# Raw rows to the transposes, a seventh row buffer, and a convolution on GpSimd

## What was changed

- Tile 0's first projection and both tiles' expert queries take transposes of the raw rows of x. The gains are applied where the transposes are taken out of PSUM (`mix_g`, new columns `ffn_g`), and the factor of the root mean square where the products are taken out of PSUM.
- SyncE waits for the constants before the first weight unit.
- A seventh row buffer lies in the half of `hrow` that the other tile doesn't use, for gathers 24 to 227 and from 256 on.
- Tile 0's convolution is on GpSimd, two instructions for each tap, between gathers.
- The output sums of tile 0's last layer are taken after the transposes of the next pass; those of its first layer are mixed with rows from a share of 0.92 on.
- In the attention groups of kind "mla" two gate units, not one, come ahead of the transposes.

```diff
-BUF = [n % 5 if n < 15 else (n - 10) % NB for n in range(2 * TT * SLOTS)]
+def allowed(n):
+    return list(range(NB - 1)) + ([NB - 1] if n >= 15 else []) + ([NB] if 24 <= n < 228 or n >= 256 else [])
+BUF = []
+for _n in range(2 * TT * SLOTS):
+    BUF.append(min(allowed(_n), key=lambda b: max([m for m in range(_n) if BUF[m] == b], default=b - NB - 1)))
...
-            o += [(name, g, 0) for name in ("q", "r", "k", "v")] + gate[:1] + prev + gate[1:]
+            o += [(name, g, 0) for name in ("q", "r", "k", "v")] + gate[:2] + prev + gate[2:]
...
+        def row_buf(n):
+            b = BUF[n]
+            return rows[:, b, :] if b < NB else hrow[:, 1 - n // (2 * SLOTS), :]
@@ VectorE @@
                 while peer["n"] < peer["lo"] + round((peer["hi"] - peer["lo"]) * f):
                     slot()
-                    if conv["k"] is not None:
-                        conv_tap(conv["l"], conv["k"])
-                        conv["k"] = conv["k"] + 1 if conv["k"] < TAPS - 1 else None
...
-            def add_out(t, alpha):
+            def add_out(t, alpha, between=None):
                 for d in range(4):
+                    if between is not None:
+                        mix(between + 0.02 * d)
                     seen["bank"] += 1
...
-                if t == 0:
-                    norm_x0()
                 take_xT(split, "mix_g")
...
-                        link(V.tensor_tensor(gate, psP[:, c % 2, :], bgrow[:, 512 * m:512 * (m + 1)], ALU.add))
+                        link(V.scalar_tensor_tensor(out=gate, in0=psP[:, c % 2, :], scalar=rsx[:, 0:1], in1=bgrow[:, 512 * m:512 * (m + 1)],
+                                                    op0=ALU.mult, op1=ALU.add))
...
+                take_xT(split, "ffn_g", (0, 1))
                 dve.wait_ge(ssx_ready, t + 1)
                 link(V.tensor_reduce(ssum[:, t:t + 1], ssx, AX, ALU.add))
                 dve.sem_inc(ssum_ready, 1)
+                take_xT(split, "ffn_g", (2, 3))
...
-                    V.scalar_tensor_tensor(out=hrow[:, t, w], in0=x_sb[:, t, w], scalar=rsx[:, t:t + 1], in1=grow[t][:, w],
-                                           op0=ALU.mult, op1=ALU.mult).then_inc(h2_ready, 1)
-                take_xT(split, "copy")
+                    own.add(V.scalar_tensor_tensor(out=hrow[:, t, w], in0=x_sb[:, t, w], scalar=rsh[:, t:t + 1], in1=grow[t][:, w],
+                                                   op0=ALU.mult, op1=ALU.mult))
...
+                if r == 3:
+                    add_out(0, 0.0)
+                    layer_end(1, 0, 2)
                 mix(early[0])
...
-                    if t == 0 and g == 0:
-                        conv.update(k=0, l=l)
...
-                mix(1.0)
-                add_out(t, ALPHA if l == 0 else 0.0)
+                if r == 1:
+                    add_out(t, ALPHA, 0.92)
+                    mix(1.0)
+                    layer_end(l, t, r)
+                elif r == 2:
+                    mix(1.0)
+                else:
+                    add_out(t, ALPHA if l == 0 else 0.0)
+                    layer_end(l, t, r)
@@ GpSimd @@
+            steps = iter([(l, k) for l in range(LAYERS2) for k in range(2 * TAPS)])
             for n in range(4 * SLOTS):
                 gather(n)
+                m = n - 2 * SLOTS
+                for _ in range(1 if 24 <= m < 86 else 2 if 174 <= m < 190 else 1 if 190 <= m < 220 else 0):
+                    l, k = next(steps)
+                    conv(l, 0, k)
@@ SyncE @@
             sp.dma_start(x_sb[:, 0, :], a["x"][:, 0, :]).then_inc(x_in, 16)
+            sp.wait_ge(k_in, 32)
@@ ScalarE @@
                 take_xT(split, "mix_g")
                 if t == 0:
+                    norm_x(0)
                     startup_end()
+                by = {} if t else {"scale": rsx[:, 0:1]}
...
-                        A((q_raw, k_raw)[i % 2], taken(("e", t, "pq", i)), ACT.Copy).then_inc(chunk_taken, 1)
+                        A((q_raw, k_raw)[i % 2], taken(("e", t, "pq", i)), ACT.Copy, scale=rsh[:, t:t + 1]).then_inc(chunk_taken, 1)
...
+                if r != 2:
+                    layer_squares(t, r)
@@ TensorE @@
-                x_first(split, hrow[:, t, :], normed, ("a", t, "cq", 0))
+                if t == 0:
+                    x_first(split, x_sb[:, 0, :], x_here, ("a", t, "cq", 0))
+                else:
+                    x_first(split, hrow[:, t, :], lambda r: pe.wait_ge(h_norm, 2 + r), ("a", t, "cq", 0))
...
-                x_first(split, hrow[:, t, :], lambda r: pe.wait_ge(h2_ready, 4 * t + r + 1), ("e", t, "pq", 0))
+                x_first(split, x_sb[:, t, :], lambda r: pe.wait_ge(x_added, 4 * t + r + 1), ("e", t, "pq", 0))
...
-                        pe.wait_ge(*((conv_done, l + 1) if t else (conv_dve, l + 1)))
+                        pe.wait_ge(conv_done, r)
```

More of the change, by code:

```diff
@@ L42 @@
         ("conv_w", 2 * CC * TAPS), ("conv_b", 2 * CC), ("cln_g", 2 * CC), ("cln_b", 2 * CC), ("head_g", 2),
-        ("ln_g", 16), ("ln_b", 16)]
+        ("ln_g", 16), ("ln_b", 16), ("ffn_g", 16)]
 COL = {}
@@ L292, in build @@
         arrived = [sem(f"unit_arrived{i}") for i in range(RING)]
-        row_in = [sem(f"row_in{b}") for b in range(NB)]
+        row_in = [sem(f"row_in{b}") for b in range(NB + 1)]
         N_IN = 4
@@ L348, in slot @@
                 if s < SLOTS:
-                    V.tensor_tensor_reduce(out=rows[:, b, :], in0=rows[:, b, :], in1=hrow[:, t, :], scale=1.0, scalar=0.0,
+                    V.tensor_tensor_reduce(out=row_buf(n), in0=row_buf(n), in1=hrow[:, t, :], scale=1.0, scalar=0.0,
                                            op0=ALU.mult, op1=ALU.add, accum_out=dots[t][:, k:k + 1]).then_inc(row_used, 1)
@@ L356, in slot @@
                         dve.wait_ge(row_used, n)
-                    V.scalar_tensor_tensor(out=x_sb[:, t, :], in0=rows[:, b, :], scalar=dots[t][:, k:k + 1], in1=x_sb[:, t, :],
+                    V.scalar_tensor_tensor(out=x_sb[:, t, :], in0=row_buf(n), scalar=dots[t][:, k:k + 1], in1=x_sb[:, t, :],
                                            op0=ALU.mult, op1=ALU.add).then_inc(row_used, 1)
                 peer["n"] += 1
[L361 to L377, removed]
             def stage(m):
@@ L386, in mix, with take_xT @@
                     slot()
-                    if conv["k"] is not None:
-                        conv_tap(conv["l"], conv["k"])
-                        conv["k"] = conv["k"] + 1 if conv["k"] < TAPS - 1 else None
-            def take_xT(split, how):
-                for r in range(4):
+            def take_xT(split, how, which=range(4)):
+                for r in which:
                     seen["xt"] += 1
@@ L401, in take_xT @@
                         c, src = 4 * r + j, psX[:, r % 2, P * j:P * (j + 1)]
-                        if how == "mix_g":
-                            ins = V.tensor_scalar(hT[:, c, :], src, col("mix_g", c), None, ALU.mult)
+                        if how in ("mix_g", "ffn_g"):
+                            ins = V.tensor_scalar(hT[:, c, :], src, col(how, c), None, ALU.mult)
                         elif how == "ln":
@@ L418, in rope @@
                 link(V.tensor_tensor(x2, x2, t1, ALU.add))
[L420 to L424, removed]
             def startup():
@@ L838, in gather @@
                     pool.wait_ge(ids_ready, 4)
+                if BUF[n] == NB and NB not in BUF[:n]:
+                    pool.wait_ge(xt_done, 12)
                 if PREV[n] is not None:
                     pool.wait_ge(row_used, PREV[n] + 1)
-                pool.indirect_dma_start(out=rows[:, b, :], out_offset=None, in_=a["peer_u" if s < SLOTS else "peer_v"],
+                pool.indirect_dma_start(out=row_buf(n), out_offset=None, in_=a["peer_u" if s < SLOTS else "peer_v"],
                                         in_offset=bass.IndirectOffsetOnAxis(ap=eid[t][:, k:k + 1], axis=0)).then_inc(row_in[b], 16)
@@ L853, in conv @@
                     head = convh[:, :, 0:TAPS - 1]
-                    own.link(nc.gpsimd.tensor_copy(head, hist[l]))
+                    if t == 0:
+                        own.add(nc.gpsimd.memset(head, 0.0))
+                        own.link(nc.gpsimd.tensor_copy(hist[l], convh[:, :, P:P + TAPS - 1]))
+                    else:
+                        own.link(nc.gpsimd.tensor_copy(head, hist[l]))
                 if not second:
@@ L917, in norm_x, with take_xT @@
                     act.sem_inc(h_norm, 1)
[L918 to L924, removed]
+                else:
+                    for d in range(4):
+                        w = slice(512 * d, 512 * (d + 1))
+                        A(hrow[:, t, w], x_sb[:, t, w], ACT.Copy, scale=rsx[:, t:t + 1]).then_inc(h_norm, 1)
+            def take_xT(split, how, which=range(4)):
+                for r in which:
                     seen["xt"] += 1
@@ L932, in take_xT @@
                         c, src = 4 * r + j, psX[:, r % 2, P * j:P * (j + 1)]
-                        if how == "mix_g":
```

(73 more changed lines are left out.)

33 lines of the change are left out of this document (14 added, 19 removed).

## What the kernel has to compute

```python
def rms_norm(x, g): ...                      # x / sqrt(mean(x*x) + 1e-6) * g
h = rms_norm(x, mix_norm_g[layer]); proj = einsum('bsd,de->bse', h, w_in[layer])
x = x + einsum('bse,ed->bsd', merged, w_out[layer])
h2 = rms_norm(x, ffn_norm_g[layer])
x = x + peer_ffn(h2, w_peer_q[layer], ...)   # per position: 128 rows u, 128 rows v; sum of w * gelu(u . h2) * v
...
for layer in range(2):                       # second block
    h = u * sigmoid(glu_gate)
    h = causal depthwise conv (31 taps) of h, + b_dw
    h = silu(layer_norm(h, ln_g, ln_b)) @ w_pw
    ...
    x = layer_norm(ALPHA * x + concatenate([ya, yb, yc]) @ w_out, ln_g, ln_b)
```

## Baseline

| | |
|---|---|
| time, median of 3 (lowest to highest) | 3310.55 us (3309.51 to 3313.42) |
| profiled execution, time / span | 3310.15 us / 3308.4 us |
| PE busy | 2485.7 us, 75% |
| VectorE (DVE) busy | 1669.7 us, 50% |
| ScalarE (ACT) busy | 473.1 us, 14% |
| GpSimd (POOL) busy | 944.2 us, 29% |
| HBM read | 1189.01 MB, 360 GB/s over the span |
| the chain that ended last | DMA 38%, PE 37%, DVE 16%, POOL 5% |

### One profiled run, no edit

One profiled execution on the slowest core, in us unless ns is written; L12 is line 12 of the kernel. 1 busy time (PEld: TensorE's weight loads), 2 busy tenths in 40 slices (PEclk: granted clock), 3 DMA queues, 4 the chain that ended last, 5 costly groups with the idle time before them and its releaser, 6 DMA issues.

```text
span 3308.4 us, 19064 instructions
## 1 busy us (share of the span) xinstructions
PE 2485.7 (75%) x6764; PEld 1186.4 (36%) x6764; DVE 1669.7 (50%) x2184; ACT 473.1 (14%) x1143; POOL 944.2 (29%) x643
## 2 busy tenths in 40 slices
PE   7999998955847767566878266545645579999998
PEld 3444444422323333233333123222322234444453
DVE  1101111886667577566788857665985641011101
ACT  3221222111101101110101001010100011111211
POOL 0000000244444354244323324432432314400800
PEclk9999999977978888877999698778878889999999
DMA  8787786999999999999999999999999988887876
GB/s 312 258 297 270 256 285 223 370 407 420 422 422 409 421 405 422 422 402 421 400 421 412 391 422 422 421 380 421 422 389 421 422 352 287 273 289 268 276 259 224
DMA packets 166174, 1192.40 MB, mean 360 GB/s; under 512 B 18488, under 2 KB 18744, under 8 KB 21952
## 3 DMA queue, kind: packets, MB, share of 16 engines
q1 hardware_dynamic: 90320, 644.13, 51.8%
q0 software_dynamic: 73872, 537.95, 39.3%
q10 hardware_dynamic: 1888, 9.10, 0.7%
HBM read 1189.01 MB, written 2.10 MB: 360 GB/s over the span
## 4 chain that ended last, share of the span: by engine, by line
DMA 38%; PE 37%; DVE 16%; POOL 5%; issue 4%; ACT 2%; DVEq 0%; ACTq 0%
PE psP L1202 25%; DMA rows<-in_peer_v,tk 19%; DMA rows<-in_peer_u,tk 15%; PE psO L1236 6%; DVE rows L349 5%; POOL rows L841 5%; DVE x_sb L357 4%; DMA ring<-in_w 2%; PE psO L1244 2%; DMA ring<-in_wq 1%; DVE work L373 1%; PE psX L1295 1%; PE psX L1280 1%; PE psX L1318 1%; PE psX L1214 0%
## 5 line engine op out<-in xcount | busy, mean ns | idle before, releaser
L1202 PE MATMUL psP<-ring,hT 128*128 128x512 f32 x3584 | 1636.8, 610 | 122.2 <-DMA ring<-in_w 114.0
L1202 PEld LDWEIGHTS psP<-ring,hT 128*128 128x128 f32 x3584 | 683.0, 196 | 989.1 <-issue 798.7
L841 POOL DMA_INDIRECT rows<-in_peer_u,tk x256 | 404.6, 1581 | 1229.1 <-DVEq L684 605.8
L357 DVE SCALAR_TENSOR_TENSOR x_sb<-rows,tk,x_sb 128x2048 f32<-128x2048 f32 x256 | 601.9, 2351 | 283.6 <-DMA rows<-in_peer_v,tk 259.9
L349 DVE CUSTOM_DVE_ANT_0 rows<-rows,hrow 128x2048 f32<-128x2048 f32 x256 | 580.6, 2290 | 238.2 <-DMA rows<-in_peer_u,tk 233.1
L841 POOL DMA_INDIRECT rows<-in_peer_v,tk x256 | 394.7, 1542 | 644.9 <-DVE x_sb L357 570.7
L1236 PE MATMUL psO<-ring,work 128*128 128x512 f32 x832 | 380.4, 610 | 0.5 <-DMA ring<-in_w 0.5
L1328 PE MATMUL psX<-kst,work 128*128 128x128 f32 x128 | 26.9, 349 | 269.4 <-DVEq L510 215.0
L1236 PEld LDWEIGHTS psO<-ring,work 128*128 128x128 f32 x832 | 159.9, 198 | 182.2 <-issue 181.5
L507 DVE SCALAR_TENSOR_TENSOR work<-psX,small,work 128x128 f32<-128x128 f32 x96 | 27.0, 344 | 194.7 <-PE psX L1318 194.3
L958 ACT ACTIVATE work<-work,small 128x256 f32<-128x256 f32 (+1 forms) x128 | 56.6, 443 | 475.5 <-DVEq L489 475.5
(11 more groups left out here) (318 smaller groups left out, 1543.3 us busy)
## 6 DMA issues: line engine op xcount, KB each, us to landing
ring<-in_w SPq DMA_DIRECT2D x572, 1024.0 KB, 7.7
ring<-in_wq SPq DMA_DIRECT2D x32, 1024.0 KB, 8.1
ring<-in_w SPq DMA_DIRECT2D x8, 512.0 KB, 11.3
rows<-in_peer_u,tk POOLq DMA_INDIRECT x256, 17.6
rows<-in_peer_v,tk POOLq DMA_INDIRECT x256, 18.7
x_sb<-in_x SPq DMA_DIRECT2D x2, 1024.0 KB, 6.4
rows<-in_gate_bias SPq DMA_DIRECT2D x1, 2048.0 KB, 12.7
work<-in_sub_keys ACTq DMA_DIRECT2D x2, 1024.0 KB, 9.2
```

The lines of the kernel that those rows point to most:

```text
L357: V.scalar_tensor_tensor(out=x_sb[:, t, :], in0=rows[:, b, :], scalar=dots[t][:, k:k + 1], in1=x_sb[:, t, :], op0=ALU.mult, op1=ALU.add).t ...
L841: pool.indirect_dma_start(out=rows[:, b, :], out_offset=None, in_=a["peer_u" if s < SLOTS else "peer_v"], in_offset=bass.IndirectOffsetOnA ...
L1202: last = MM(psP[:, c % 2, 0:wide], src[:, kk, :], w[:, k, :], start=(kk == 0 and not begun), stop=(kk == 4 * nu - 1))
```

## Timing with the edit

Change in run time: -0.65%.

The changed kernel takes 3288.91 us (median of 4 runs, 3286.82 to 3293.41) against 3310.41 us (median of 4, 3309.51 to 3313.42): a ratio of 0.9935, 95% interval 0.9918 to 0.9953. It is 21.5 us faster. The profiled execution has a span of 3285.0 us, 23.4 less than before.

What follows compares the result with a forecast made beforehand. PE was taken to bound the kernel up to about 600 us and after about 2700 us, nearly full DMA between. Gaps (24 us) and middle (12 us) made 36 less than 3310.55: 3274 us, range 3250 to 3300.

Steps and rivals of the forecast that it cites:

- The three gaps of TensorE: At the start, before the expert queries and before a second block: shortening three idle stretches of PE gains 24 us together.
- The start: First projection, begun at 17.41 us, can begin near 12 with raw rows transposed and constants loaded first: 5 us go.
- the wait ahead of the expert queries: Between last output sum (544.68) and first query projection (558.40): about 3 us of transposes and evictions stay, 10 to 11 go.
- the wait for the output sums ahead of tile 1's second block: Sums copied from 2696.20, projection at 2707.70: moving the sums behind the transposes takes away about 8 us.
- The middle: Between about 600 and 2700 us: only idle DMA can be won, perhaps 40 us in all, of which 12 come back.
- GpSimd has the room: Middle: rows come about every 4 us; gather plus one convolution instruction take 2.9, with two 4.1, for 16 gathers only.
- The rival: GpSimd's instructions stretch beside VectorE to 2.5 us, hold back gathers; 45 us lost against 24 won, near 3331; slower: chance 0.08.
- Its last step: After 124 stretched GpSimd instructions hold back gathers, TensorE waits for the later end of the convolution; part of 45 us lost.
- the 12 us: Middle: tile 1's earlier transposes, the seventh buffer and a VectorE without convolution give back a quarter to a third of 40.

## Looking back

### Why the prediction was right in its range and wrong in a term

The forecast was 3274 us, between 3250 and 3300, and 3288.91 lies inside. The direction is right; the gain is 21.5 us where 36 were forecast. That it lies inside is in part luck: one large cost was missed, and two gains beside it were missed or too small.

**Main cause.** Everything in the change but the convolution makes the kernel 62 us faster: with tile 0's convolution put back on VectorE and all else as changed it took 3246.11 us. The convolution on GpSimd gives 42.8 of them back. Moved alone in the kernel before, it cost 56.2 us. What is left is the 21.5 us measured.

**The three gaps of TensorE: right as read in the timeline.** The start was to give 5 us, and the first projection came 5.1 us earlier; the wait ahead of the expert queries 10 to 11 and gave 11.6; the wait for the output sums ahead of tile 1's second block 8 and gave 9.5. That is 26.2 us for a term of 24. No run undid one of these alone. That the start's gain reaches the end by itself is not shown: 3.7 us of it were left at the long run of projections behind it, and with one gate unit instead of two ahead of the transposes tile 0's attention ended no earlier than in the kernel before.

**The middle: wrong in sign.** Between these gaps the better filled DMA was to give back 12 us, and 16 us were lost: attention of tile 1 gained 16.0, and the two passes with tile 0's convolution lost 33 without the gap at their end. The step that failed is "GpSimd has the room": 1.58 us for a gather and 1.27 us for one convolution instruction were added and set against 4 us a row. Three things are wrong in it. First, the mean of 4 us a row is not the rate where it counts. TensorE waits for counts of rows, and while it waits the ring of weights fills and only rows are loaded: then a row was taken every 3.44 us in the kernel with the convolution on VectorE. Second, the durations were means over stages where the other engine did little. Beside VectorE's row instructions an add took up to 3.20 us instead of 1.26, a multiply 2.23 instead of 1.06, and a gather 2.73 instead of 0.98; two instructions and a gather took 4.8 to 7.4 us, not 4.1. Third, a sum below the period isn't room for an engine that issues transfers in its own order: the next gather is issued only after the convolution instruction, and the DMA fell to 210 GB/s in a window of 20 us with POOL 92% busy. TensorE's waits for VectorE, which gets there by counts of rows, grew by 38 us in the two passes. The wait for the last tap is not what grew: 23.6 and 5.4 us in the changed kernel stand against 10.8 and 18.5 us of a wait for ScalarE with the convolution on VectorE. And with two instructions behind each gather earlier in layer 1 the wait of 23.6 us vanished and the kernel took 20.7 us more.

Whether slow instructions or their bare number cost more was not separated. At 1.05 us for a multiply, 1.26 us for an add and 0.98 us for a gather the engine would need 2.0 to 3.3 us a row, less than 3.44, so the stretching has a large part in it; that is argued, not run.

The Trainium skill, page "SBUF — State Buffer", section "SBUF: two separate sides", says that VectorE and GpSimd have one pair of SBUF ports in common, and that an instruction of VectorE with two SBUF inputs and a GpSimd instruction that reads SBUF exclude each other for the whole instruction. By that rule, the trace agrees for the add: it started at 2396.93 us inside a row instruction with two SBUF inputs, ended 1.12 us after it, and so took 3.20 us. It agrees as well for the 22 adds that began inside a row instruction: 15 ended 1.1 us behind it, and beside the other seven it was the row instruction that took 3.6 to 4.1 us.

**The rival: right in mechanism, near in size.** It was that GpSimd's instructions stretch beside VectorE, to 2.5 us, and hold back the gathers, for a loss of 45 us; the loss was 42.8 us in the changed kernel and 56.2 us alone. No working led to the 45, so its nearness is luck. The stretch was smaller in the mean: taking off tile 1's instructions, which run alone, an add of tile 0 took 1.74 us and a multiply 1.36. Its last step, that TensorE waits for the later end of the convolution, came true in layer 1 (23.6 us), but over the two layers that wait and the one it replaces are equal, 29 us. The end at 3331 us did not come, because the gains beside it were larger than 24.

**Two terms that were missed or too small.** The second gate unit ahead of the transposes was part of the change and had no term; with one unit again the kernel took 15.2 us more. VectorE's work on q and k then keeps TensorE for 2.1 us in each of four groups of tile 0's attention, 8.6 us together; the rest of the 15 us was not traced to a wait, and part of what the traced execution shows of it is a lower granted clock (0.83 from 40 to 60 us, against 1.00). And the seventh buffer was put into the 12 us together with other things; taken away, it cost 28.4 us with the convolution on GpSimd and 19.5 us without. It brought attention of tile 1 from 955.8 to 946.9 us, at 420 instead of 416 GB/s. Why a seventh buffer still helps with the DMA above 410 GB/s in the mean was not traced.

### What to carry to other kernels

Be wary of arithmetic on the engine that issues the transfers of a stage bound by them. Its share of busy time (29% here) did not show the cost; look at the tightest stretch, where rows are taken fastest, and at what releases the next issue there. When an instruction is moved beside another engine, take its duration from a place where both are busy: here an add took 1.26 us alone and up to 3.20 us beside VectorE. And when a change has many parts, sum them one by one: a part that costs 43 us was hidden behind parts that gave 62.

### What was not expected of the hardware

- Instructions of GpSimd and VectorE stretched one another in both directions. A multiply of GpSimd took 1.05 us or 2.2 to 2.5, an add 1.27 or 2.5 to 3.2; where they were short inside a row instruction of VectorE, that took 3.4 to 4.1 us instead of 2.3 or 2.35. VectorE's two kinds of row instruction went from 2290 and 2351 ns in the mean to 2419 and 2458, and back to 2290 and 2351 with the convolution on VectorE.
- Gathers were held in the same way: all 87 that began inside a row instruction in the two passes ended 0.8 to 0.9 us behind it, and took 1.5 to 3.0 us for it instead of about 1.
- Above 410 GB/s one more row buffer of 1 MB still moved the rate by 1%, and with it the kernel by 0.6%.
